# One 512-column product for the weight's high part in the FFN input projections

**Profile.** The page is one execution under the profiler, slowest core; times in us unless marked ns, Lnnn a source line. Parts: engine busy times, 40 slices in busy tenths (PEclk is TensorE's granted clock), DMA queues, the critical chain, the costliest instruction groups (busy, mean ns, idle before and its releaser), DMA issues.

```text
span 1582.6 us, 24350 instructions
## 1 busy us (share of the span) xinstructions
PE 1531.6 (97%) x10180; PEld 1333.4 (84%) x10180; DVE 1163.2 (73%) x1316; ACT 869.4 (55%) x1019; POOL 80.8 (5%) x81
## 2 busy tenths in 40 slices
PE   7999999979999999999999999999999999999998
PEld 7999979867899998967999986788888888888886
DVE  5766759855677777455766754569989898997996
ACT  5343456443534445365344343567777777777674
POOL 0100012210132200000000001000000000000000
PEclk9999999999999999999999999989999999999999
DMA  8877724112677874334877720349998998998993
GB/s 332 316 295 273 266 107 148 66 32 105 263 305 298 326 266 160 134 107 189 325 297 270 264 94 1 135 179 363 347 357 320 346 363 309 366 355 299 375 339 132
DMA packets 56784, 388.86 MB, mean 246 GB/s; under 512 B 10128, under 2 KB 10464, under 8 KB 12768
## 3 DMA queue, kind: packets, MB, share of 16 engines
q1 hardware_dynamic: 55280, 378.79, 63.8%
q0 software_dynamic: 1392, 8.47, 1.4%
HBM read 386.18 MB, written 1.06 MB: 245 GB/s over the span
## 4 chain that ended last, share of the span: by engine, by line
PE 87%; DVE 6%; ACT 4%; DMA 2%; issue 1%; DVEq 0%; ACTq 0%
PE bank L302 24%; PE bank L303 24%; PE bank L304 24%; PE bank L1286 4%; PE bank L1821 1%; DMA sb_ada_raw<-in_ada 1%; DVE sb_wlo L269 1%; PE bank L2054 1%; PE bank L2014 1%; ACT sb_whi L265 1%; DMA sb_raw<-in_ffn 1%; PE bank L2362 1%; PE bank L2396 1%; PE bank L1877 1%; PE bank L1852 1%
## 5 line engine op out<-in xcount | busy, mean ns | idle before, releaser
L269 DVE TENSOR_TENSOR sb_wlo<-sb_raw,sb_whi 128x2048 fp32r<-128x2048 f32 x137 | 317.6, 2319 | 169.6 <-ACT sb_whi L265 169.6
L302 PE MATMUL bank<-sb_xhi,sb_whi 128*128 128x256 f32 x1344 | 382.7, 285 | 4.8 <-DVE sb_xlo L589 2.6
L303 PE MATMUL bank<-sb_xlo,sb_whi 128*128 128x256 f32 x1344 | 380.9, 283 | 0.0
L304 PE MATMUL bank<-sb_xhi,sb_wlo 128*128 128x256 f32 x1344 | 380.8, 283 | 0.0
L265 ACT ACTIVATE sb_whi<-sb_raw 128x2048 fp32r<-128x2048 f32 x137 | 261.4, 1909 | 159.9 <-PE bank L304 154.5
L302 PEld LDWEIGHTS bank<-sb_xhi,sb_whi 128*128 128x128 f32 x1344 | 258.3, 192 | 9.0 <-issue 4.7
L303 PEld LDWEIGHTS bank<-sb_xlo,sb_whi 128*128 128x128 f32 x1344 | 258.3, 192 | 1.1
L304 PEld LDWEIGHTS bank<-sb_xhi,sb_wlo 128*128 128x128 f32 x1344 | 258.4, 192 | 0.0
L2326 DVE TENSOR_TENSOR sb_wlo<-sb_raw,sb_whi 128x2048 fp32r<-128x2048 f32 x84 | 191.1, 2289 | 13.7 <-ACT sb_whi L2320 13.0
L302 PE MATMUL bank<-sb_whi,sb_slots_hi 128*128 128x512 f32 x448 | 182.4, 407 | 0.0
L304 PE MATMUL bank<-sb_whi,sb_slots_lo 128*128 128x512 f32 x448 | 177.1, 395 | 0.0
(11 more groups left out here) (449 smaller groups left out, 2373.9 us busy)
## 6 DMA issues: line engine op xcount, KB each, us to landing
sb_raw<-in_ffn SPq DMA_DIRECT2D x98, 1024.0 KB, 5.9
sb_raw<-in_moe SPq DMA_DIRECT2D x86, 1024.0 KB, 5.5
sb_ada_raw<-in_ada SPq DMA_DIRECT2D x32, 1536.0 KB, 8.4
sb_cst<-in_moe SPq DMA_DIRECT2D x28, 1024.0 KB, 6.2
sb_xn<-in_moe SPq DMA_DIRECT2D x27, 1024.0 KB, 5.8
sb_ada_raw<-in_moe SPq DMA_DIRECT2D x27, 1024.0 KB, 6.4
sb_raw<-in_w_in SPq DMA_DIRECT2D x13, 1024.0 KB, 4.8
sb_raw<-in_na_qk SPq DMA_DIRECT2D x8, 1024.0 KB, 4.9
```

The source lines that it names most:

```text
L269: e.tensor_tensor(wlo[s][:, :], raw[s][:, :], whi[s][:, :], ALU.subtract).then_inc(s_lo[s], 1)
L302: e.matmul(dst, wh, xh, start=first, stop=False, skip_group_check=skip)
L303: e.matmul(dst, wh, xl, start=False, stop=False, skip_group_check=skip)
L304: return e.matmul(dst, wl, xh, start=False, stop=last, skip_group_check=skip)
```

**Old kernel.**

| | before |
|---|---|
| median of 3 runs | 1582.53 us (1582.27 to 1586.07) |
| span of the profiled execution (no time of its own is listed beside the three runs) | 1582.6 us |
| TensorE busy | 1531.6 us, 97% |
| VectorE busy | 1163.2 us, 73% |
| ScalarE busy | 869.4 us, 55% |
| mean granted TensorE clock | 0.988 |
| chain that ended last | PE 87%, DVE 6%, ACT 4%, DMA 2%, issue 1% |
| mean DMA rate | 246 GB/s |

**Task.**

```python
def swiglu_ffn(x, w_in, w_out):            # D_FF = 2816
    gate, up = jnp.split(x @ w_in, 2, axis=-1)
    return (jax.nn.silu(gate) * up) @ w_out
...
def first_block(x, ...):
        x = x + 0.5 * swiglu_ffn(rms_norm(x, norm_ffn1[l]), ffn1_w_in[l], ffn1_w_out[l])
        x = x + token_mixer(rms_norm(x, norm_mix[l]), ...)
        x = x + 0.5 * swiglu_ffn(rms_norm(x, norm_ffn2[l]), ffn2_w_in[l], ffn2_w_out[l])
...
def _swiglu(h, w_gu, w_down):              # second_block: FFN_DIM = 2816
    gate, up = jnp.split(h @ w_gu, 2, axis=-1)
    return (jax.nn.silu(gate) * up) @ w_down
```

**Patch.** The high and the low part of the activations become one tensor, so that one matmul of 512 columns multiplies the weight's high part by both, and its two halves land in the two halves of a PSUM bank. The weight's low part still meets the high part alone, 256 columns. Gate and up take two banks each. The two halves are added at eviction: ScalarE copies the second half to SBUF and VectorE adds the first half to it, once for gate (before silu, which now reads SBUF) and once for up (before the multiplication).

```diff
-        xhi = sb("xhi", [P, KT, T], F32R)
-        xlo = sb("xlo", [P, KT, T], F32R)
+        xsplit = sb("xsplit", [P, 2, KT, T], F32R)
+        xhi, xlo = xsplit[:, 0, :, :], xsplit[:, 1, :, :]
...
+        GATES, UPS = banks[:, 4:6, :], banks[:, 6:8, :]
+        def product_apart(e, dst, w, k, first, last):
+            wh, wl = w
+            e.matmul(dst, wh, xsplit[:, :, k, :], start=first, stop=False, skip_group_check=True)
+            return e.matmul(dst[:, T:2 * T], wl, xhi[:, k, :], start=False, stop=last, skip_group_check=True)
...
             def a_silu(e, j):
+                if not paired:
+                    e.wait_ge(s_gate, g0 + j + 1)
+                    e.activation(sil[:, :, :], sil[:, :, :], ACT.Silu).then_inc(s_silu, 1)
+                    return
...
+            def v_gate(e, j):
+                e.wait_ge(s_gate_low, g0 + j + 1)
+                e.tensor_tensor(sil[:, :, :], GATES[:, :, 0:T], sil[:, :, :], ALU.add).then_inc(s_gate, 1)
+            def a_gate(e, j):
+                e.wait_ge(s_used[A_], b0[A_] + j + 2)
...
+                e.activation(sil[:, :, :], GATES[:, :, T:2 * T], ACT.Copy).then_inc(s_gate_low, 1)
+            def a_up(e, j):
+                e.wait_ge(s_used[B_], b0[B_] + j + 2)
...
+                e.activation(h[:, :, :], UPS[:, :, T:2 * T], ACT.Copy).then_inc(s_up_low, 1)
...
             def v_mult(e, j):
+                if not paired:
+                    e.wait_ge(s_up_low, g0 + j + 1)
+                    e.tensor_tensor(h[:, :, :], UPS[:, :, 0:T], h[:, :, :], ALU.add).then_inc(s_up, 1)
+                    e.wait_ge(s_silu, u0 + j + 1)
+                    e.wait_ge(s_up, g0 + j + 1)
+                    e.tensor_tensor(h[:, :, :], sil[:, :, :], h[:, :, :], ALU.mult).then_inc(s_mult, 1)
+                    return
...
-                        l = product(e, dst[:, m * T:(m + 1) * T], wtile(s, k * CW + m * P),
-                                    (xhi[:, k, :], xlo[:, k, :]), k == 0, k == KT - 1)
+                        l = product_apart(e, dst[:, m, :], wtile(s, k * CW + m * P), k, k == 0, k == KT - 1)
...
             def act_unit(e, j):
+                a_up(e, j - 1)
                 a_hhi(e, j - 1)
                 high(e, B_, b0[B_] + j)
+                a_gate(e, j)
                 a_silu(e, j)
                 high(e, A_, b0[A_] + j + 1)
                 high(e, C_, b0[C_] + j)
...
             def dve_unit(e, j):
                 v_mult(e, j - 1)
                 v_hlo(e, j - 1)
                 low(e, B_, b0[B_] + j)
+                v_gate(e, j)
                 low(e, A_, b0[A_] + j + 1)
                 if has_ada(j):
                     v_ada(e, j, (0, 1))
                 low(e, C_, b0[C_] + j)
                 if has_ada(j):
                     v_ada(e, j, (2,))
```

More of the change, by code:

```diff
@@ L171, in sem @@
             return stack.enter_context(nc.semaphore(name))
-        bank = [stack.enter_context(nc.psum_tensor(f"bank{i}", [P, 512], F32)) for i in range(8)]
+        banks = stack.enter_context(nc.psum_tensor("bank", [P, 8, 512], F32))
+        bank = [banks[:, i, :] for i in range(8)]
         pe, act, dve, pool, sp = (Lane(sem("done_" + n)) for n in ("pe", "act", "dve", "pool", "sp"))
@@ L346, in build_program @@
         s_half_act, s_half_dve = sem("xn_by_act"), sem("xn_by_dve")
-        tally = {"acc": 0, "sum": 0, "scaled": 0, "stat": 0, "diag": 0, "turned": 0, "xn": 0, "table": 0, "alone": 0}
+        tally = {"acc": 0, "sum": 0, "scaled": 0, "stat": 0, "diag": 0, "turned": 0, "xn": 0, "table": 0, "alone": 0, "unpaired": 0}
         HALVES = [(b, f) for b in range(NB) for f in range(2)]
@@ L610, in build_program @@
         s_ctmp = sem("h_before_weighting")
+        s_gate_low, s_gate, s_up_low, s_up = (
+            sem(n) for n in ("gate_low_copied", "gate_parts_added", "up_low_copied", "up_parts_added"))
         units_before = [0]
         GATE, UP = bank[4], bank[5]
+        GATES, UPS = banks[:, 4:6, :], banks[:, 6:8, :]
[3 more added lines that the diff above has]
+            return e.matmul(dst[:, T:2 * T], wl, xhi[:, k, :], start=False, stop=last, skip_group_check=True)
         def ffn(w, n, ada_first, ada_n, parts, following, ada_after=None, weight=None, rolled=False, prelude=None, halved=None,
@@ L618, in ffn @@
             units_before[0] += n
+            g0 = tally["unpaired"]
+            tally["unpaired"] += 0 if paired else n
             hhi2, hlo2 = [hhi], [hlo]
@@ L657, in a_silu @@
             def a_silu(e, j):
-                whole = B_ if paired else A_
-                e.wait_ge(s_used[whole], b0[whole] + j + 2)
+                if not paired:
[3 more added lines that the diff above has]
+                e.wait_ge(s_used[B_], b0[B_] + j + 2)
                 if not isinstance(j, int) or u0 + j > 0:
@@ L662, in a_silu @@
                 e.activation(sil[:, :, :], GATE[:, :], ACT.Silu).then_inc(s_silu, 1)
+            def v_gate(e, j):
+                if paired:
+                    return
+                e.wait_ge(s_gate_low, g0 + j + 1)
+                e.tensor_tensor(sil[:, :, :], GATES[:, :, 0:T], sil[:, :, :], ALU.add).then_inc(s_gate, 1)
+            def a_gate(e, j):
+                if paired:
+                    return
+                e.wait_ge(s_used[A_], b0[A_] + j + 2)
+                if u0 + j > 0:
+                    e.wait_ge(s_mult, u0 + j)
+                e.activation(sil[:, :, :], GATES[:, :, T:2 * T], ACT.Copy).then_inc(s_gate_low, 1)
+            def a_up(e, j):
+                if paired:
+                    return
+                e.wait_ge(s_used[B_], b0[B_] + j + 2)
+                if u0 + j > 0:
+                    e.wait_ge(s_hlo, u0 + j)
+                e.activation(h[:, :, :], UPS[:, :, T:2 * T], ACT.Copy).then_inc(s_up_low, 1)
             def v_hlo(e, j):
@@ L714, in p_in @@
                 e.wait_ge(s_lo[s], b0[s] + j + 2)
-                if not isinstance(j, int) or u0 + j > 0:
-                    e.wait_ge(free_sem, u0 + j)
+                if g0 + j > 0:
+                    e.wait_ge(free_sem, g0 + j)
                 for m in range(CW // P):
                     for k in range(KT):
-                        l = product(e, dst[:, m * T:(m + 1) * T], wtile(s, k * CW + m * P),
-                                    (xhi[:, k, :], xlo[:, k, :]), k == 0, k == KT - 1)
+                        l = product_apart(e, dst[:, m, :], wtile(s, k * CW + m * P), k, k == 0, k == KT - 1)
                 l.then_inc(s_used[s], 1)
@@ L728, in p_first @@
                     e.wait_ge(halved, 1)
-                if u0 > 0:
-                    e.wait_ge(s_silu, u0)
+                if g0 > 0:
+                    e.wait_ge(s_gate, g0)
                 for k in range(KT):
@@ L735, in p_first @@
                     for m in range(CW // P):
-                        l = product(e, GATE[:, m * T:(m + 1) * T], wtile(A_, k * CW + m * P),
-                                    (xhi[:, k, :], xlo[:, k, :]), k == 0 and m == 0, k == KT - 1, skip=True)
+                        l = product_apart(e, GATES[:, m, :], wtile(A_, k * CW + m * P), k, k == 0, k == KT - 1)
                 l.then_inc(s_used[A_], 1)
@@ L782, in pe_unit @@
             def pe_unit(e, j):
-                p_in(e, j, A_, GATE, s_silu)
+                p_in(e, j, A_, GATES, s_gate)
                 p_down(e, j - 1, C_, b0[C_] + j - 1)
-                p_in(e, j, B_, UP, s_mult)
+                p_in(e, j, B_, UPS, s_up)
             def units(e, body):
@@ L824, in act_ffn @@
                     prelude(e)
+                a_gate(e, 0)
                 a_silu(e, 0)
@@ L828, in act_ffn @@
                 act_unit(e, n - 2)
+                a_up(e, n - 2)
                 a_hhi(e, n - 2)
                 high(e, B_, b0[B_] + n - 1)
+                a_gate(e, n - 1)
                 a_silu(e, n - 1)
@@ L834, in act_ffn @@
                 high(e, A_, b0[A_] + n)
+                a_up(e, n - 1)
                 a_hhi(e, n - 1)
@@ L841, in dve_ffn @@
                 low(e, C_, b0[C_])
+                v_gate(e, 0)
                 low(e, A_, b0[A_] + 1)
@@ L849, in dve_ffn @@
                 low(e, B_, b0[B_] + n - 1)
+                v_gate(e, n - 1)
                 if has_ada(n - 1):
@@ L865, in pe_ffn @@
                     p_first(e)
-                    p_in(e, 0, B_, UP, s_mult)
+                    p_in(e, 0, B_, UPS, s_up)
                 units(e, pe_unit)
                 pe_unit(e, n - 2)
-                p_in(e, n - 1, A_, GATE, s_silu)
-                p_in(e, n - 1, B_, UP, s_mult)
+                p_in(e, n - 1, A_, GATES, s_gate)
+                p_in(e, n - 1, B_, UPS, s_up)
                 p_down(e, n - 2, C_, b0[C_] + n - 2)
```

**Forecast.** The ring through VectorE and ScalarE, about 17.2 to 17.4 us a unit against TensorE's 16.9, was to become the limit; with waits at network edges about 6 us a network, 18 for three, giving 1600 us, range 1588 to 1608.

**Outcome.** New time over old: 1.0184, so slower.

The change makes the kernel slower: 1611.78 us (median of 4, 1610.71 to 1615.47) against 1584.3 us for the kernel before beside it, a ratio of 1.0184 with a 95% interval of 1.0165 to 1.0203. The profiled execution took 1615.47 us, with a span of 1613.7.

The account below looks back on a forecast made before the run.

Parts of the forecast that it names:

- Main cause: Eviction work added on VectorE and ScalarE makes their ring the limit, 0.15 to 0.3 us in each of 8 units; slower 0.80.
- The ring's length: VectorE and ScalarE loop in the dense networks, run without waiting for TensorE: 17.4 us a unit, about 17.2 with overlap.
- TensorE's gain: Dense networks' matmuls: 7 us saved over 1056 products, a unit falling from 17.07 to 16.86 us on TensorE.
- The waits at the edges: TensorE waits 1 to 2 us at each network's start; in its last unit up waits for B's split, delayed about 3.4.
- Together about 6 us a network, 18 for three: Sum per dense network of start waits, the ring's excess in 8 units and the last unit's delay of about 3.4 us.
- The strongest way to the other side: Ring has more slack, TensorE keeps pace: 7 us saved less some 3 at the edges, 1578 us; faster given 0.10.
- the two pitches: TensorE's matmul starts in the dense networks: 0.233 us apart at 512 columns, 0.120 at 256; a pair 0.352.

**Why the prediction was right in kind and too small in size.**

**Main cause, as forecast.** The measured loss comes from the eviction that the change adds, not from its matmuls. The two adds on VectorE, together with silu's and the split's place in the two engines' fixed order, make a ring (each step released by the one before, in a loop that closes once a unit) of 17.23 us a unit, longer than the 17.04 us that TensorE took before. With the adds and copies kept and the wide matmul undone the kernel took 1615.15 us, 2.1% above the kernel before. With the wide matmul kept and the adds and copies left out it took 1571.36 us, 0.7% below. With one ScalarE copy moved ahead of silu, and nothing else, the changed kernel took 1583.66 us, level with the kernel before (1.0007). So the loss comes from the serial order and not from the amount of work: VectorE is busy for 74% of the span and still sets the pace. The work is not free in the better order either, which stays 12 us above the 1571.36 us of the wide matmul without adds and copies.

**The ring's length was right.** The prediction summed 17.2 to 17.4 us a unit from single durations, and the trace has 17.23.

**TensorE's gain was a little undersized.** The prediction priced one 512-column matmul in place of two of 256 at 7 us in all, from starts 0.233 us apart at 512 columns and 0.120 at 256. With the products alone a unit takes 16.74 us where 16.86 were forecast, and the kernel gains 10 us (ratio 0.993, 0.9904 to 0.9957). In the changed kernel the ring hides all of it.

**The waits at the edges were right.** TensorE's first wait for the split of the next gate chunk (A) grew from 0.44 to 2.04 us in the first network (1 to 2 us more were forecast), and its wait in the last unit for the split of the up chunk (B) is 3.54 us there, 2.59 in the second network and 3.53 in the third (3.4 were forecast).

**The step that failed is "Together about 6 us a network, 18 for three".** Its terms were 1 to 2 us at a network's start, 1 to 2 us for the ring in eight units and 3.4 us in the last unit. The table sets against them what the changed kernel lost on the kernel before, by TensorE's starts: from a network's first product to its first down product, on to the last down product ahead of the last unit, and on to the next one behind the last unit's wait.

| lost, us | first network | second | third | sum | forecast |
|---|---|---|---|---|---|
| at the start | 2.81 | 1.63 | 0.52 | 4.96 | 3 to 6 |
| in the units between | 0.57 | 10.26 | 1.47 | 12.30 | 3 to 6 |
| in the last unit | 5.02 | 3.80 | 5.82 | 14.64 | 10.2 |

That is 31.9 us; the stages outside these stretches gave 1.4 back. Two things were put at nothing because the terms came from one undisturbed unit. First, in the second network GpSimd adds to a bias in four of the units, and VectorE is slower meanwhile: 2.31 us for a reduction that takes 1.22, and units of 20.21, 18.92, 19.38 and 19.09 us where others take 17.23, 8.7 us more in all. The kernel before had the same slowing (reductions of 2.30 us, its multiplications 18.5 to 20.2 us and then 13.8 to 14.8 apart by turns) and lost almost nothing, since VectorE caught up in its idle time: TensorE waited there once, for 0.31 us. A ring that sets the pace has no such reserve and passes the delay on. Without GpSimd's additions the changed kernel took 1607.08 us against 1615.1 beside it. The Trainium skill, "GPSIMD Engine Reference", section 8, says that GpSimd shares its SBUF interfaces with VectorE and that the two contend when VectorE has two inputs in SBUF. The trace agrees: the reduction and the split, which both read two SBUF tensors, are the ones that stretch, while an add of gate, which reads PSUM and SBUF, took 0.68 us beside GpSimd as it does elsewhere.

Second, the waits cost more than themselves: 9.7 of the 14.6 us in the last units are the waits, and the rest, 5.0, is about what TensorE's clock accounts for. Behind the 3.54 us wait the granted clock is 0.57 for 3.80 us, mostly its lower level of 1.2 GHz, and a pair of a 512- and a 256-column matmul takes 0.64 us and not 0.36. That is about 1.6 us lost (an estimate, 3.80 x 0.43). The ends of the other two networks show the same slowing: 0.63 for 4 us behind 2.59 us of idling, about 1.5 us, and 0.50 for 4.2 us and 0.88 for the next 4.8 behind 3.53 us, about 2.7. In the kernel before, without these waits, the clock is 1.00 at all three ends. The Trainium skill, "TensorE: Matmul & The Clock Gate", Part 1, says that the clock is gated to half by how busy the engine has been. The trace agrees, since the slow stretches follow the long waits. Not every long wait is followed by one: in the kernel with the wide matmul undone the third network's last wait was 3.31 us and the clock behind it stayed at 1.00. There the last two adds of up stand 13.11 us apart, in the changed kernel 15.25, so at that place the clock cost about 2 us. No run set the clock on purpose; its share rests on these readings.

**The strongest way to the other side**, a ring with more slack than summed and 1578 us, is refuted by the pitch of 17.23 us. It describes the kernel with the one copy moved, in which TensorE keeps the pace, and that came out at 1583.66 us.

That version keeps none of the gain of 7 to 10 us in its total. Its trace shows 4.1 us of waits in the last units, about 3 us more than before in two early ones, and behind the longer of these (2.31 us) a granted clock of 0.59 for 4 us, some 1.6 us more by estimate. That would make up most of the gain; no run took these away, so it is not shown.

**What to carry to other kernels.**

Before work is moved from a bound engine to engines with idle time, add up the loop that the helpers run through among themselves, in their program order and with their waits for each other; if that ring is longer than the bound engine's period, it sets the pace however low their busy share is. Look for an instruction in that ring that waits for another engine while an independent one stands behind it: moving the copy ahead of silu recovered the 1.8%. Then check what else slows the helpers, here GpSimd, because slack that used to absorb it is gone.

**What the runs showed of the hardware that was not expected.**

- A unit with alternating 512-column and 256-column matmuls takes 16.74 us, less than the 16.86 that the two pitches, read in separate streams, add up to.
- VectorE's reduction of 128x1024 from two SBUF tensors takes 2.31 us while GpSimd adds 128x512 tiles, against 1.22. An add that reads PSUM and SBUF was not slowed: in the run with the copy moved it took 0.69 us wholly inside a GpSimd add of 1.59 us.
- After 3.54 us without a matmul the next 3.80 us ran at a granted clock of 0.57, so this wait cost about half as much again. Behind a wait of 3.31 us in another run the clock stayed at 1.00.
